# Two passes for each head of a bidirectional mLSTM, with the next head's q/k work inside the second

**Trace summary.** One profiled execution on the slowest core, in us unless ns is written; L12 is line 12 of the kernel. 1 busy time (PEld: TensorE's weight loads), 2 busy tenths in 40 slices (PEclk: granted clock), 3 DMA queues, 4 the chain that ended last, 5 costly groups with the idle time before them and its releaser, 6 DMA issues.

```text
span 2453.3 us, 37528 instructions; the slowest of 8 cores (2447.5 to 2453.3 us)
## 1 busy us (share of the span) xinstructions
PE 1940.3 (79%) x11504; PEld 1023.2 (42%) x11504; DVE 837.1 (34%) x2100; ACT 1037.6 (42%) x2625; POOL 414.4 (17%) x582
## 2 busy tenths in 40 slices
PE   2885976967959999994435976958859769999996
PEld 1353453543534544441212453543534534544442
DVE  3128045162271321113333155172270542311123
ACT  5457465484481321112222465484474642311122
POOL 0003012030030002211111022040130220012225
PEclk9997997997979999997777997998979979999999
DMA  9011020030113303217421020020200222013216
GB/s 223 1 24 22 1 44 1 1 44 1 20 26 46 50 3 50 35 18 206 124 73 52 1 45 1 1 45 1 31 14 1 44 44 44 10 18 46 41 48 227
DMA packets 40289, 105.69 MB, mean 43 GB/s; under 512 B 2720, under 2 KB 2720, under 8 KB 39968
## 3 DMA queue, kind: packets, MB, share of 16 engines
q0 software_dynamic: 25984, 51.58, 14.1%
q1 hardware_dynamic: 14112, 51.72, 6.6%
HBM read 138.09 MB, written 16.78 MB: 63 GB/s over the span
## 4 chain that ended last, share of the span: by engine, by line
PE 70%; DVE 13%; issue 9%; DMA 3%; ACT 3%; POOL 1%; DVEq 1%; SPq 0%; ACTq 0%; POOLq 0%
PE ps L333 64%; DVE arena L891 4%; DMA arena<-x 3%; DVE arena L820 2%; DVE arena L894 2%; PE ps L504 2%; DVE arena L913 1%; PE ps L425 1%; DVE arena L900 1%; PE ps L471 1%; PE ps L345 1%; POOL arena L1069 1%; DVE arena L899 1%; PE ps L401 1%; POOL arena L1011 0%
## 5 line engine op out<-in xcount | busy, mean ns | idle before, releaser
L333 PE MATMUL ps<-arena 128*128 128x512 bf16 (+3 forms) x8704 | 1726.3, 357 | 120.3 <-DVE arena L900 28.9
L333 PEld LDWEIGHTS ps<-arena 128*128 128x128 bf16 x8704 | 833.6, 100 | 949.6 <-issue 238.3
L891 DVE SCALAR_TENSOR_TENSOR arena<-arena,ps 128x512 f32<-128x512 f32 x256 | 190.4, 744 | 55.9 <-PE ps L428 38.5
L745 ACT ACTIVATE arena<-ps,arena 128x512 f32<-128x512 f32 x64 | 44.0, 687 | 361.3 <-PE ps L333 361.3
L345 PE MATMUL ps<-arena 128*128 128x128 bf16 x256 | 32.4, 307 | 183.3 <-DVE arena L820 179.9
L425 PE MATMUL ps<-arena 128*128 128x256 bf16 x512 | 94.1, 296 | 102.6 <-DVE arena L894 102.6
L944 DVE SCALAR_TENSOR_TENSOR arena<-arena,ps 128x512 f32<-128x512 f32 x64 | 44.0, 687 | 363.6 <-PE ps L333 363.6
L1057 POOL TENSOR_TENSOR arena<-arena 128x512 bf16<-128x512 f32 x64 | 80.7, 1261 | 451.7 <-DVE arena L945 451.7
L604 ACT CAST arena<-ps 128x512 bf16<-128x512 f32 x128 | 75.1, 587 | 169.7 <-PE ps L333 169.7
L863 DVE SCALAR_TENSOR_TENSOR arena<-arena 128x256 f32<-128x256 f32 x128 | 54.5, 425 | 264.0 <-ACT arena L640 264.0
L1018 POOL TENSOR_TENSOR arena<-arena 128x128 bf16<-128x128 bf16 x256 | 106.3, 434 | 176.0 <-ACT arena L650 175.5
(11 more groups left out here) (101 smaller groups left out, 1664.9 us busy)
## 6 DMA issues: line engine op xcount, KB each, us to landing
arena<-x SPq DMA_DIRECT2D x64, 512.0 KB, 6.2
arena<-w_blk POOLq DMA_DIRECT2D x24, 1024.0 KB, 9.7
y<-arena SPq DMA_DIRECT2D x32, 512.0 KB, 3.8
arena<-w_blk POOLq DMA_DIRECT2D x8, 1536.0 KB, 19.1
arena<-w_blk POOLq DMA_DIRECT2D x4, 2048.0 KB, 18.0
arena<-w_blk POOLq DMA_DIRECT2D x16, 256.0 KB, 4.3
arena<-params SPq DMA_DIRECT2D x1, 1096.0 KB, 8.3
arena<-consts POOLq DMA_DIRECT2D x1, 640.0 KB, 45.2
```

Source lines behind the costliest of these rows:

```text
L333: ins = e.matmul(out, l, r, start=(i == 0), stop=(i == n - 1))
L891: e.scalar_tensor_tensor(Cst[i % 2][:, dr].rearrange("p a b -> p (a b)"), Cst[(i + 1) % 2][:, dr].rearrange("p a b -> p (a b)"), g_dec[:, ...
```

**Old kernel.**

| what | before |
|---|---|
| time, median of 2 runs | 2455.44 us (2454.44 to 2456.43) |
| the profiled execution's own time | 2454.8 us |
| its span on the slowest core | 2453.3 us (cores 2447.5 to 2453.3) |
| mean granted TensorE clock | 0.915 to 0.917 of full speed |
| busy: TensorE, VectorE, ScalarE, GpSimd | 1940.3, 837.1, 1037.6, 414.4 us |
| chain that ended last | PE 70%, DVE 13%, issue 9%, DMA 3%, ACT 3% |
| HBM | 138.09 MB read, 16.78 MB written |

**Computes.**

```python
h = rms_norm(x, norm_pre_g)                      # x: [16, 2048, 1024] float32
proj = h @ w_in
u_a, z_a, q, k, v, o, z_b, gates, g_a, g_b = split(proj)
y_a = mix(multiscale_pool(u_a)) * pool_scale * silu(z_a)          # branch A
q, k = silu(centred_depthwise_conv(concat(q, k), conv_qk_w) + conv_qk_b)   # width 5
# branch B: 4 heads of 256, chunks of 128 tokens, one scan in each direction
#   C_t = f_t C_{t-1} + i_t k_t v_t^T,  n_t = f_t n_{t-1} + i_t k_t
#   h_t = (q_t C_t) / max(|q_t . n_t|, 1), stabilised by a running maximum
h_fwd = mlstm_direction(q, k, v, i_pre[0], f_pre[0])
h_bwd = flip(mlstm_direction(flip(q), flip(k), flip(v), flip(i_pre[1]), flip(f_pre[1])))
hb = h_fwd + h_bwd
y_b = rms_per_head(hb) * mlstm_norm_g * sigmoid(o) * silu(z_b)
merged = sigmoid(g_a + b0) * (y_a @ w_proj_pool) + sigmoid(g_b + b1) * (y_b @ w_proj_mlstm)
y = x + rms_norm(merged @ w_out, norm_post_g)
```

**Patch.** Each head is done in two passes. `v_stage` now goes through the tiles from the last to the first: v is projected, copied out of PSUM twice, weighted for the forward (`vF`) and the backward direction (`vB`), k is transposed, and the backward state is updated; its scaled bf16 copy is kept for every tile in `CbB`. `scan_stage` then goes forward: for each tile it does the forward state, one score product masked for both directions, both numerators, the output gates of the next tile, and the normalisation, gating and transposes of earlier tiles. Between them lie the q/k projection and convolution of the next head, one group of each a tile. The first head's q/k work is in `first_qk`; in sequence 0 it is interleaved with the normalisation and transposes of x. The states carry the key sums n as a 257th column, and the weights of all tiles follow from a running maximum that `gates_state` works out once a sequence in 31 small VectorE steps. q/k projections use one PSUM bank (6), convolutions one (7), gates one (3). x buffers go from 8 to 6, y and residual buffers from 2 to 3. The order of `f_u`, `f_ya`, `f_merge` and of the output loop is kept.

The core of the diff, with new lines only; what it replaces stands in the stages of the same names above:

```diff
 in build(): buffers
+qTB = al([2, S], BF16); kTB = al([2, S], BF16)
+qTA = ybT[:, 6:8]
+qTs, kTs = (qTA, qTB), (kTA, kTB)
+ktok = al([NT, 256], BF16)
+vF = al([NT, 257], BF16); vB = al([NT, 257], BF16)
+CbB = al([NT - 1, 2, 257], BF16)
+CbF = [al([2, 257], BF16) for _ in range(2)]
+Cst = [al([2, 257]) for _ in range(3)]
+tno = [al([256]) for _ in range(2)]
+szb = [al([256]) for _ in range(2)]
+gate = [al([256]) for _ in range(3)]
+Sp = [al([2, 128], BF16) for _ in range(2)]
+hA = [al([256]) for _ in range(2)]
+hh_ = [al([256]) for _ in range(2)]
+hg = [al([256]) for _ in range(8)]
+yb = [al([256], BF16) for _ in range(3)]
...
+def qk_order(h, n):
+    return (n % 4, n // 4) if h == 0 else (n // NG, n % NG)
+def qk_row(h, ci):
+    return qkx[ci] if h == 0 else qkr[ci % 2]
+def tokens_of(j):
+    return NT - 1 - j
...
 in pe_program()
+    def qk_proj(sq, h, n):
+        hq = sq * NH + h
+        ci, g = qk_order(h, n)
+        if h == 0:
+            e.wait_ge(s_xe, sq * NT + 4 * g + 4)
+            if n == 0 and sq > 0:
+                e.wait_ge(s_oy, NT * sq)
+        if (h == 0 and n < 4) or (h > 0 and g == 0):
+            e.wait_ge(s_wq[ci], 16 * (hq + 1))
+        e.wait_ge(s_qke, hq * GQ + n)
+        group(pf(6), [(wqk[:, ci, c, :], xT[:, c, g * 512:(g + 1) * 512]) for c in range(8)], s_qk)
+    def qk_conv(sq, h, m):
+        hq = sq * NH + h
+        ci, g = qk_order(h, m)
+        right = min(g + 1, NG - 1)
+        e.wait_ge(s_diag, 20 * hq + 5 * (ci + 1))
+        e.wait_ge(s_qke, hq * GQ + (right * 4 + ci if h == 0 else ci * NG + right) + 1)
+        e.wait_ge(s_cvo, hq * GQ + m)
+        row = qk_row(h, ci)
+        group(pf(7), [(diag[:, ci * 5 + j], row[:, g * 512 + j:g * 512 + j + 512]) for j in range(5)], s_cv)
...
+    def first_qk(sq):
+        if sq == 0:
+            for t in range(4):
+                x_tile(0, t)
+        for n in range(GQ):
+            if sq == 0 and n + 4 < NT:
+                x_tile(0, n + 4)
+            if n % 4 == 0:
+                e.wait_ge(s_xe, sq * NT + n + 4)
+                gates(sq, n // 4)
+            qk_proj(sq, 0, n)
+            if n >= 6:
+                qk_conv(sq, 0, n - 6)
+        gates_sums(sq)
+        for m in range(GQ - 6, GQ - 3):
+            qk_conv(sq, 0, m)
+        gates_max(sq)
+        for m in range(GQ - 3, GQ):
+            qk_conv(sq, 0, m)
...
+    def v_stage(sq, h):
+        for j in range(NT + 1):
+            if j < NT:
+                t = tokens_of(j)
+                if j >= 2:
+                    if j % 2 == 0:
+                        e.wait_ge(s_vA, hh * HALF + j // 2)
+                    else:
+                        e.wait_ge(s_vD, hh * HALF + j // 2)
+                group(pf(3 + j % 2)[:, 0:256], [(xT[:, c, t * 128:(t + 1) * 128], wv[:, 0:2, c, :]) for c in range(8)], s_v)
+            if j >= 1:
+                t = tokens_of(j - 1)
+                if j == 1:
+                    e.wait_ge(s_cvo, (hh + 1) * GQ)
+                e.wait_ge(s_kte, hh * NT + j - 1)
+                for c in range(2):
+                    ins = e.transpose(pb16(5)[:, c * 128:(c + 1) * 128], kT[:, c, t * 128:(t + 1) * 128], identb)
+                ins.then_inc(s_kt, 1)
+            if j >= 2:
+                t = tokens_of(j - 2)
+                if j == 2:
+                    e.wait_ge(s_vw, 2 * (hh + 1))
+                if j % 2 == 0:
+                    e.wait_ge(s_vA, hh * HALF + (j - 2) // 2 + 1)
+                else:
+                    e.wait_ge(s_vD, hh * HALF + (j - 2) // 2 + 1)
+                e.wait_ge(s_kte, hh * NT + j - 1)
+                e.wait_ge(s_cu, hh * 2 * NU + j - 2)
+                for c in range(2):
+                    ins = e.matmul(two(0)[:, c], ktok[:, t, c * 128:(c + 1) * 128], vB[:, t], start=True, stop=True)
+                ins.then_inc(s_P, 1)
...
+    def scan_stage(sq, h):
+        e.wait_ge(s_vA, (hh + 1) * HALF)
+        e.wait_ge(s_vD, (hh + 1) * HALF)
+        e.wait_ge(s_kte, (hh + 1) * NT)
+        s_mul(hh, kT, qT, 0)
+        gate_mul(hh, 0)
         for t in range(NT):
             n = hh * NT + t
             tc_ = slice(t * 128, (t + 1) * 128)
+            if t < NU:
+                e.wait_ge(s_cu, hh * 2 * NU + NU + t)
+                for c in range(2):
+                    ins = e.matmul(two(0)[:, c], ktok[:, t, c * 128:(c + 1) * 128], vF[:, t], start=True, stop=True)
                 ins.then_inc(s_P, 1)
+                s_mul(hh, kT, qT, t + 1)
+                gate_mul(hh, t + 1)
+            e.wait_ge(s_sp, n + 1)
+            e.wait_ge(s_h, n)
+            fwd = [(Sp[t % 2][:, 0], vF[:, t])]
+            bwd = [(Sp[t % 2][:, 1], vB[:, t])]
+            if t > 0:
+                e.wait_ge(s_cbF, hh * NU + t)
+                fwd += [(qT[:, c, tc_], CbF[t % 2][:, c]) for c in range(2)]
             else:
+                e.wait_ge(s_cbB, (hh + 1) * NU)
+            if t < NT - 1:
+                bwd += [(qT[:, c, tc_], CbB[:, t, c]) for c in range(2)]
+            group(pf(4)[:, 0:257], fwd)
+            group(pf(5)[:, 0:257], bwd, s_N)
+            if h + 1 < NH:
+                qk_proj(sq, h + 1, t)
+            if t >= 6:
+                if t + 1 < NT:
+                    e.wait_ge(s_sp, n + 2)
+                y_trans(hh, t - 6)
+            if h + 1 < NH and t >= 2:
+                qk_conv(sq, h + 1, t - 2)
+        if h + 1 < NH:
+            for m in range(GQ - 2, GQ):
+                qk_conv(sq, h + 1, m)
...
 in act_program()
+    def v_stage(sq, h):
         hh = sq * NH + h
         if h == 0:
+            e.wait_ge(s_gA, (sq + 1) * 5)
             if sq > 0:
+                for k in range(NY):
+                    e.wait_ge(s_yo[k], 16 * len(range(k, sq * NT, NY)))
+        for j in range(NT + 1):
+            if j < NT and j % 2 == 0:
+                t = tokens_of(j)
+                e.wait_ge(s_v, hh * NT + j + 1)
+                for dr in range(2):
+                    ins = e.activation((vF, vB)[dr][:, t, 0:256], pf(3)[:, 0:256], AF.Identity, scale=g_w[:, dr, t, h:h + 1])
+                ins.then_inc(s_vA, 1)
+            if h > 0:
+                y_late(hh - 1, j)
...
+    def scan_stage(sq, h):
         hh = sq * NH + h
+        gate_acts(hh, 0)
         for t in range(NT):
             n = hh * NT + t
+            if t < NU:
+                u = hh * 2 * NU + NU + t
+                e.wait_ge(s_cu, u + 1)
+                if t >= 1:
+                    e.wait_ge(s_N, n)
+                e.activation(CbF[(t + 1) % 2], Cst[u % 3], AF.Identity, scale=g_keep[:, 0, t + 1, h:h + 1]).then_inc(s_cbF, 1)
+                gate_acts(hh, t + 1)
+            e.wait_ge(s_rd, n + 1)
+            if n >= 2:
+                e.wait_ge(s_h, n - 1)
+            e.activation(hA[t % 2], pf(4)[:, 0:256], AF.Identity, scale=rd2[t % 2][:, 0]).then_inc(s_hA, 1)
+            if t >= 1:
+                h_square(hh, t - 1)
+            if t >= 5:
+                y_out(hh, t - 5)
+            if t >= 6:
+                y_evac(hh, t - 6)
+            if h + 1 < NH and t >= 2:
+                qk_silu(sq, h + 1, t - 2)
+        if h + 1 < NH:
+            for m in range(GQ - 2, GQ):
+                qk_silu(sq, h + 1, m)
...
 in dve_program()
+    def update(hh, u, first, keep):
+        g = hh * 2 * NU + u
+        e.wait_ge(s_P, g + 1)
+        if u >= 3:
+            if u - 3 < NU:
+                e.wait_ge(s_cbB, hh * NU + u - 2)
+            else:
+                e.wait_ge(s_cbF, hh * NU + u - 3 - NU + 1)
+        if first:
+            e.tensor_copy(Cst[g % 3], two(0)).then_inc(s_cu, 1)
+        else:
+            e.wait_ge(s_cu, g)
+            e.scalar_tensor_tensor(Cst[g % 3], Cst[(g - 1) % 3], keep, two(0), ALU.mult, ALU.add).then_inc(s_cu, 1)
...
+    def v_stage(sq, h):
         hh = sq * NH + h
         if h == 0:
+            e.wait_ge(s_gA, (sq + 1) * 5)
+            if sq > 0:
+                for k in range(NY):
+                    e.wait_ge(s_yo[k], 16 * len(range(k, sq * NT, NY)))
+        for j in range(NT + 1):
+            if h > 0 and j == 0:
+                rms(hh - 1, NG - 1)
+            if j < NT and j % 2 == 1:
+                t = tokens_of(j)
+                e.wait_ge(s_v, hh * NT + j + 1)
+                for dr in range(2):
+                    ins = e.tensor_scalar((vF, vB)[dr][:, t, 0:256], pf(4)[:, 0:256], g_w[:, dr, t, h:h + 1], None, ALU.mult)
+                ins.then_inc(s_vD, 1)
+            if j >= 1:
+                t = tokens_of(j - 1)
+                e.wait_ge(s_kt, hh * NT + j)
+                e.tensor_copy(ktok[:, t], pb16(5)[:, 0:256]).then_inc(s_kte, 1)
+            if j >= 2:
+                update(hh, j - 2, j == 2, g_keep[:, 1, tokens_of(j - 2), h:h + 1])
...
+    def s_mask(hh, t):
+        n = hh * NT + t
+        e.wait_ge(s_S, n + 1)
+        if n >= 2:
+            e.wait_ge(s_N, n - 1)
+        e.tensor_tensor(Sp[t % 2], pf(2)[:, 0:128].unsqueeze(1).broadcast_to([128, 2, 128]), maskFB, ALU.mult).then_inc(s_sp, 1)
```

(160 more changed lines are left out.)

726 lines of the change are left out of this document (306 added, 420 removed).

**Predicted.** TensorE was taken to bound most of the kernel and the new forward tiles, VectorE the backward pass. Head stages of 525 us against 660 (sequence 1) and 556 against 737 (sequence 0) save 315 us: 2140 us, range 2060 to 2250.

**Outcome.** The kernel now needs 1.6% less time.

The changed kernel takes 2414.06 us in the median against 2455.4 us beside it: ratio 0.9844, 95% interval 0.9816 to 0.9873. It is 41 us faster (1.6%, so less than 2%) where 315 us had been forecast, and 2414 lies above the range of 2060 to 2250.

The account below looks back on a forecast made before the run.

Parts of the forecast that it names:

- The start, counted at 91 us to the first head's v: Start of sequence 0: the first head's q/k work overlaps x loading and costs about 25 us exposed; 91 us to v.
- A full forward tile at 6 us: Forward tiles with q/k work inside: TensorE sets them at some 6 us, VectorE's share 4.6 us, ScalarE's 4.7; 16 take 96 us.
- The last head's forward pass at 55 us: Last head of a sequence: no next q/k work to place between forward steps, so about 55 us.
- Hand-overs at 10 us for four heads: Hand-overs in the head stages: 10 us in all within sequence 1's sum of 525 us.
- The first head's q/k work of sequence 1 at 60 us: Start of sequence 1's head stages: the first head's q/k work costs about 60 us exposed.
- The backward pass at 28 us: Backward pass of each head: VectorE sets it, about 1.7 us a tile, 28 us.
- The output loop at 13.7 us a tile, unchanged: Output stage with the next sequence's normalisation: stays a serial loop of about 13.7 us a tile; deeper y buffers don't shorten it.
- The rival, single PSUM banks and in-order waits that make a forward tile 14 us: Forward tiles: 14 us in place of 6, 768 us more over 96 tiles, 2910 us; chance of slower 0.02.

**Why the prediction was wrong.**

The forecast was 2140 us, 315 us saved; 41 us were. **Main cause:** the forward pass and the start were counted as busy time of the busiest engine, but both hold serial rounds through three engines, and a round's waits also take TensorE's clock down. With these waits removed at three places (y copied ahead of the division, a head-norm chain of five operations in place of eleven, x normalised before the q/k work begins) the kernel took 2267 us, 7.6% under the kernel before instead of 1.6%. That is 147 of the 274 us between forecast and measurement.

By stretches, those 274 us are 90 at the start, 101 in the last heads of the two sequences, 94 in the six heads with q/k work inside and 8 in the first head's q/k work of sequence 1, less 20 elsewhere. The forecast had counted 91 us up to v at the start, 85.5 us from v on for a last head, 126.5 us for each of the others, and 60 us for that q/k work.

- **The start, counted at 91 us to the first head's v: wrong, by 90 us, the largest single stretch.** The forecast had x loading hide most of the first head's q/k work. v came at 181 us, 50 us later than before the change. A tile of x went through square, root, scaling, transposes, projection and convolution one after another, 10.5 to 13.0 us in each of the last five rounds, with two table loads. Putting x first again gave 52 us. Holding the convolutions, and with them the table loads, behind the last x tile gave nothing, for they then ran one by one at 1.2 GHz, 3.22 us each; what the table loads alone cost is not isolated.
- **A full forward tile at 6 us: right for the ordinary tile, 6.1 us with TensorE idle 0.3; wrong for every fourth, 8.5 us.** The head norm's eleven dependent operations of 4 elements were spread over four tiles as part of VectorE's 4.6 us. In the trace they block that engine's queue for 3.2 us, with the state update behind them, and TensorE then idles 2.1 us. Six of them taken out gave 65 us, ten of them 91 us. From its first finished tile to its last the pass took 93 to 99 us, close to the 96 counted for sixteen tiles, but by luck: it holds fifteen tiles, and the early ones, without y, took 5.2 us and made up for the long ones.
- **The last head's forward pass at 55 us: wrong, 93 to 96 us.** Without the next head's q/k work a tile is a round through TensorE, ScalarE and VectorE of 6.1 us at full clock and up to 8.0 us at the lower one. It was closed by one wait that the forecast never weighed: the score product and the y transposes share a PSUM bank, and ScalarE copied y out only after the division. With y moved ahead the pass took 81 to 82 us, 4.7 us in an ordinary tile, and the kernel 21 us less. With the short chain as well it took 76 us, which is still 21 us over the count.
- **Hand-overs at 10 us for four heads: wrong.** From the last forward tile of a head to the next head's first copy of k it is 10.7 to 12.7 us, and 9.1 to 10.0 us from the last state update of the backward pass to the first finished forward tile. Part of both is work that the 96 us had counted; together with the forward pass, a head with q/k work in it took 114 to 120 us where 98.5 had been counted. No run isolates this.
- **The first head's q/k work of sequence 1 at 60 us: 68 us.** Its convolutions share one bank at its end, 2.17 us each for 1.24 us of matmuls, and TensorE idles 6.5 us while the running maximum's 31 steps of 0.27 us each and the exponentials behind them end. No run isolates it.
- **The backward pass at 28 us: right,** 26 to 27 us from the first copy of k to the last state update. **The output loop at 13.7 us a tile, unchanged: right,** 13.6 us. The last sequence's, which has no next one to normalise, ended 9 us sooner; the deeper buffers are the likely reason, and no run isolates them.
- **The rival, single PSUM banks and in-order waits that make a forward tile 14 us:** no tile took that; the longest took 8.9 us. Its kind was right: a shared bank and in-order waits did hold the last head and every fourth tile, and the start's last rounds took 10.5 to 13.0 us.

What the three edits leave open is the distance from 2267 to 2140 us. v still comes at about 134 us and not 91, the last heads take 113 us each from v on where 85.5 had been counted, and the others 132 to 134 us where 126.5 had been. No run isolates these.

**What to carry to other kernels.**

When work is interleaved to fill an engine, follow one tile through all queues in program order, with every wait, shared PSUM banks among them; the busiest engine's sum is only a lower bound. Price a chain of tiny dependent operations by its steps (0.27 us each here) and see what stands behind it in its queue, rather than averaging it over tiles. Interleaving a chain of small serial steps with large matmuls spreads the chain's waits over the matmuls; where TensorE had its work in one piece, it also had its clock (1.00 for the first q/k work with x first, 0.66 to 0.75 interleaved).

**What the runs showed of the hardware.**

- The clock fell behind stalls of only 2.0 to 2.3 us, in a loop where TensorE was busy 25 of 30 us: 24 matmuls then took 6.09 us for 4.41. It did so behind some such stalls and not behind others: on another core the same 2.2 us stalls of two heads left it at 1.00. With the chain behind these stalls 1.6 us shorter, the forward pass of the heads with q/k work ran at 0.98 to 1.00.
- A granted clock of 1.00 in the first 45 to 70 us of a trace was no measurement: there was no record of it, and eight matmuls of 512 columns took 3.57 us there against 1.89 us just behind it. The matmuls' own times tell the clock.
- VectorE's scaling of an x tile took 1.28 us at the start and 3.38 us in the output loop, where GpSimd's addition of 2.34 us begins at the same time. The Trainium skill, SBUF — State Buffer, section "SBUF: two separate sides", says that a VectorE operation with two SBUF inputs and a GpSimd one lock each other out of a shared port for a whole instruction; the trace agrees, 1.28 + 2.34 = 3.62 us being an upper bound for the 3.38. Once in the sixteen tiles VectorE began first, by 0.25 us: it then took 1.28 us, and the addition 3.24 us.
- GpSimd's scaling of 514 float32 columns into bf16 took 1575 ns every time (1567 to 1582 over 120 instructions), where ScalarE needs 724 ns for the same shape. In the backward pass it is busy 1.58 of every 1.62 us. Each scaling starts 0.17 to 0.26 us after a state update ends, so it follows the round of TensorE's product and VectorE's update with almost nothing to spare; no run shows which of the two sets the 1.62 us.
